# Attention keys and queries as plain high and low arrays, and scores in three 64-row passes with both components side by side

### What is the reference?

```python
h = rmsnorm(x, g_mix[i])
u = h @ w_in[i]                                  # [fourier | q | k | v]
q = u[..., ...].reshape(b, s, N_HEADS, 2, ATTN_HEAD_DIM)     # 8 heads, 2 components, 64 channels
k = u[..., ...].reshape(b, s, N_HEADS, 2, ATTN_HEAD_DIM)
...
sc = jnp.einsum('bqhcd,bkhcd->bhcqk', qi, k).astype(jnp.float32) * scale
a = jax.nn.softmax(sc + bias[None, :, None], axis=-1)
w = a[:, :, 0] - lam.astype(jnp.float32) * a[:, :, 1]
return jnp.einsum('bhqk,bkhe->bqhe', w.astype(v.dtype), v)
```

### What does the change do?

The two key arrays of a head hold the high parts of both components (part 0) and the low parts of both (part 1), each component on its own partitions. So a K step has one ACT copy and one DVE subtraction of 128x512 where it had two of each of 64x512, and QT has one ACT copy and one DVE subtraction where it had four and two. The query's high part stands once, in half the space. S of a head becomes, for each half of the keys, three passes (hi·hi, hi·lo, lo·hi), each of two 64-row matmuls, one for each component, into two banks: 12 matmuls of 64 rows. Waits and the order of steps are as before.

```diff
-        q2 = place("q2", 180 * K, [P, HEADS, 2, P], F32R)
+        q_hi = place("q_hi", 180 * K, [P, HEADS, P], F32R)
...
             def keys_hi(s):
                 c, n = s[1:]
                 act.wait_ge(*product_done(s))
-                src = turn_bank(TURN[s])
-                for i in range(2):
-                    ins = nc.scalar.copy(k2[c % 2][own[i], i, half(n)], src[own[i], :])
-                ins.then_inc(k_his, 1)
+                nc.scalar.copy(k2[c % 2][:, 0, half(n)], turn_bank(TURN[s])).then_inc(k_his, 1)
...
                 elif kind == "QT":
                     act.wait_ge(q_tp, c + 1)
                     heads = slice(4 * c, 4 * c + 4)
-                    src = tiles(bank(4 + c))
-                    for i in range(2):
-                        for rows in own:
-                            ins = nc.scalar.copy(q2[rows, heads, i, :], src[own[i], :, :])
-                    ins.then_inc(q_his, 1)
+                    nc.scalar.copy(q_hi[:, heads, :], tiles(bank(4 + c))).then_inc(q_his, 1)
...
             def keys_lo(s):
                 c, n = s[1:]
                 dve.wait_ge(k_his, K_AT[s] + 1)
-                src = turn_bank(TURN[s])
-                for i in range(2):
-                    ins = nc.vector.tensor_tensor(k2[c % 2][own[1 - i], i, half(n)], src[own[i], :],
-                                                  k2[c % 2][own[i], i, half(n)].bitcast(F32), ALU.subtract)
-                ins.then_inc(turn_read, 1)
+                lo_part(k2[c % 2][:, 1, half(n)], turn_bank(TURN[s]), k2[c % 2][:, 0, half(n)]).then_inc(turn_read, 1)
...
                 elif kind == "QT":
                     dve.wait_ge(q_his, c + 1)
                     heads = slice(4 * c, 4 * c + 4)
-                    src = tiles(bank(4 + c))
-                    for i in range(2):
-                        ins = lo_part(q_lo[own[i], heads, :], src[own[i], :, :], q2[own[i], heads, i, :])
-                    ins.then_inc(q_los, 1)
+                    lo_part(q_lo[:, heads, :], tiles(bank(4 + c)), q_hi[:, heads, :]).then_inc(q_los, 1)
...
                     head_keys = k2[c % 2]
                     for n in range(2):
-                        for i in range(2):
-                            nc.tensor.matmul(bank(2 * i + n), q2[:, c, i, :], head_keys[:, i, half(n)],
-                                             start=True, stop=False)
-                        for i, rows in enumerate(own):
-                            ins = nc.tensor.matmul(bank(2 * i + n), q_lo[rows, c, :], head_keys[rows, i, half(n)],
-                                                   start=False, stop=True)
-                            if n == 1:
-                                ins.then_inc(score_done, 1)
+                        for m, (q, part) in enumerate(((q_hi, 0), (q_hi, 1), (q_lo, 0))):
+                            for i, rows in enumerate(own):
+                                ins = nc.tensor.matmul(bank(2 * i + n), q[rows, c, :], head_keys[rows, part, half(n)],
+                                                       start=m == 0, stop=m == 2)
+                                if n == 1 and m == 2:
+                                    ins.then_inc(score_done, 1)
```

### What did one profiled run look like?

The page is one execution under the profiler, slowest core; times in us unless marked ns, Lnnn a source line. Parts: engine busy times, 40 slices in busy tenths (PEclk is TensorE's granted clock), DMA queues, the critical chain, the costliest instruction groups (busy, mean ns, idle before and its releaser), DMA issues.

```text
span 493.3 us, 6442 instructions; the slowest of 8 cores (489.3 to 493.3 us)
## 1 busy us (share of the span) xinstructions
PE 445.1 (90%) x2428; PEld 376.4 (76%) x2428; DVE 341.5 (69%) x374; ACT 270.5 (55%) x371; POOL 122.2 (25%) x85
## 2 busy tenths in 40 slices
PE   0599989599979999999999999998779989999993
PEld 0487878377779878988799878996658868878882
DVE  1689499998861365364652445545887999998995
ACT  2776567669522343254341335245657968768573
POOL 1399722514100000030000010003242333424200
PEclk9779999979989999999999999999989999999998
DMA  8950699939801101072010311749989999999941
GB/s 172 336 194 8 189 258 308 333 121 277 270 1 49 44 36 44 2 202 98 1 43 1 86 43 44 209 116 302 323 300 256 307 326 331 333 329 324 329 148 44
DMA packets 25517, 88.01 MB, mean 178 GB/s; under 512 B 3600, under 2 KB 4112, under 8 KB 25488
## 3 DMA queue, kind: packets, MB, share of 16 engines
q1 hardware_dynamic: 25488, 87.60, 57.3%
HBM read 87.07 MB, written 0.52 MB: 178 GB/s over the span
## 4 chain that ended last, share of the span: by engine, by line
PE 66%; DVE 21%; ACT 5%; issue 4%; DMA 2%; SPq 0%; POOL 0%; POOLq 0%; ACTq 0%; DVEq 0%
PE banks L972 57%; DVE w_lo L752 14%; PE banks L998 4%; ACT w_hi L604 3%; PE banks L1132 2%; DMA x_tile<-in_x_dram 2%; PE banks L1107 1%; PE banks L1110 1%; DVE h_lo L752 1%; DVE b L825 1%; DVE x_tile L765 1%; DVE probs L867 0%; DVE gu L943 0%; ACT q L664 0%; DVE k L773 0%
## 5 line engine op out<-in xcount | busy, mean ns | idle before, releaser
L752 DVE TENSOR_TENSOR w_lo<-w_raw,w_hi 128x1024 fp32r<-128x1024 f32 x119 | 186.9, 1614 | 16.2 <-ACT w_hi L604 15.7
L604 ACT CAST w_hi<-w_raw 128x1024 fp32r<-128x1024 f32 x148 | 148.1, 1050 | 18.4 <-PE banks L972 16.1
L544 POOL TENSOR_TENSOR w_lo<-w_raw,w_hi 128x1024 fp32r<-128x1024 f32 x29 | 78.5, 2707 | 154.9 <-ACT w_hi L604 154.7
L972 PE MATMUL banks<-w_hi,h_hi 128*128 128x256 f32 (+1 forms) x304 | 93.7, 308 | 1.2 <-DVE k L773 1.2
L972 PE MATMUL banks<-w_lo,h_hi 128*128 128x256 f32 (+1 forms) x304 | 92.6, 305 | 0.0
L972 PE MATMUL banks<-w_hi,h_lo 128*128 128x256 f32 (+1 forms) x304 | 92.5, 304 | 0.0
L972 PEld LDWEIGHTS banks<-w_hi,h_hi 128*128 128x128 f32 x304 | 59.4, 195 | 3.8 <-DVE k L773 1.7
L972 PEld LDWEIGHTS banks<-w_lo,h_hi 128*128 128x128 f32 x304 | 59.5, 196 | 2.0
L972 PEld LDWEIGHTS banks<-w_hi,h_lo 128*128 128x128 f32 x304 | 59.3, 195 | 2.1
L972 PE MATMUL banks<-h_hi,w_hi 128*128 128x512 f32 x128 | 51.9, 406 | 1.9 <-DVE h_lo L752 1.4
L972 PE MATMUL banks<-h_hi,w_lo 128*128 128x512 f32 x128 | 50.9, 398 | 0.0
(11 more groups left out here) (188 smaller groups left out, 766.8 us busy)
## 6 DMA issues: line engine op xcount, KB each, us to landing
w_raw<-in_stream_dram SPq DMA_DIRECT2D x148, 512.0 KB, 9.2
x_tile<-in_x_dram SPq DMA_DIRECT2D x8, 512.0 KB, 13.5
gain_mix<-in_g_mix_dram SPq DMA_DIRECT2D x1, 512.0 KB, 8.4
pos_raw<-const_pos_dram SPq DMA_DIRECT2D x1, 512.0 KB, 14.2
distance<-const_distance_dram SPq DMA_DIRECT2D x1, 512.0 KB, 4.6
gate_f<-in_b_branch_gate_dram SPq DMA_DIRECT2D x1, 512.0 KB, 6.9
gate_a<-in_b_branch_gate_dram SPq DMA_DIRECT2D x1, 512.0 KB, 7.8
x_own<-in_x_dram SPq DMA_DIRECT2D x1, 512.0 KB, 5.2
```

Of the source, the lines that this page charges most:

```text
L544: nc.gpsimd.tensor_tensor(w_lo_buf[slot(i)][:], w_raw[slot(i)][:], w_hi_buf[i % HI_SLOTS][:].bitcast(F32), ALU.subtract)\
L604: nc.scalar.copy(w_hi_buf[i % HI_SLOTS][:], w_raw[slot(i)][:]).then_inc(w_hi, 1)
L752: return nc.vector.tensor_tensor(dst, src, hi.bitcast(F32), ALU.subtract)
L972: ins = nc.tensor.matmul(out_ap, a, b, start=first and q == 0, stop=last and q == 2)
```

### How long did it take before?

| what | number |
|---|---|
| time, median of 3 | 493.95 us (493.35 to 530.81) |
| the profiled execution: span of the slowest core | 493.3 us (cores 489.3 to 493.3) |
| busy share of the span | PE 90%, PEld 76%, DVE 69%, ACT 55%, POOL 25% |
| the chain that ended last, by engine | PE 66%, DVE 21%, ACT 5%, issue 4%, DMA 2% |
| L626, ACT cast of keys, 64x512 | 32 of 581 ns mean, 18.6 us |
| L773, DVE subtraction of keys, 64x512 | 32 of 689 ns mean, 22.0 us |
| from 50 to 118 us | PE busy 59.92, DVE 57.26, ACT 47.27 of 68 us |
| from 150 to 190 us | PE busy 40.00, DVE 17.88, ACT 14.72 of 40 us; granted clock 1.00 |

### Did it help?

The kernel now needs 1.2% less time.

The changed kernel took 488.19 us (median of 4 runs) where the kernel before took 494.06 us in the same comparison: ratio 0.988, 95% interval 0.9866 to 0.9893, so 5.9 us or 1.2% less. The forecast was 490.5 us, with a range of 486.5 to 495.

A forecast was written before the change was run, and what follows sets the result against it. From about 139 to 327 us PE alone bounds the chain; before that it passes between DVE, ACT and PE. 493.95 less 1 us (scores) and 2.5 us (copies) gives about 490.5 us, range 486.5 to 495.

The forecast's parts named there:

- The copies: Early key and query steps, before the PE-bound stage: fewer copies and subtractions gain 2 to 3.5 us, counted as 2.5.
- The scores: Heads in the PE-bound stage: six 64-row pairs at 0.3 us make a head 1.9 us, gaining about 1 us.
- The way to 497 us: Scores on PE: each 64-row pair drains, costing 0.43 us; head 2.6 us, eight heads lose 4, early gain shrinks to 1.
- The later stages: Stages after those changed: they start earlier and keep their length.

### Why was the prediction right, and which terms were too small?

The time fell from 494.06 to 488.19 us, by 5.9 us; forecast were 3.5 us, and 488.19 lies in the stated range of 486.5 to 495. That range also holds the time before, so lying in it says little; the two terms of the sum, copies and scores, have to be judged singly. The main cause is two gains that add. About 3 us come from copies with half the instructions in the stages before attention, and 2.0 us from scores on PE that change the number of rows once a head instead of twice. Another 0.6 us appear in the last stage, where a short stretch of low clock falls at another place.

**The copies: right.** The forecast was 2 to 3.5 us from the early key and query steps, counted as 2.5, and nothing from the later ones. The stretch from the first keys to the first transposed attention weights averaged 96.9 us in two kernels with the old copies and 93.9 in six with new early copies, 3.0 us less, and 3.6 between the two kernels themselves. With the old copies put back alone the kernel took 491.8 us. With them put back only in the 12 later key steps, the attention stage (from the first transposed weights to the last head's scores) took 170.51 us against 170.50, although ACT and DVE worked about 7 and 8 us more there (12 times 0.58 and 0.69): that stage lies on PE alone. The gain is the instruction count: a copy or subtraction of 64x512 takes 0.58 or 0.69 us, one of 128x512 the same. Of the 2.5 us that the first query step saves its engines, 1.75 show on core 6 (3.79 to 2.04 us), because DVE is still at a weight chunk when the one cast ends: the part that the prediction let DVE's other work hide. What the early keys gave and what the queries gave, no run separates.

**The scores: the mechanism was half seen, and the term half its size.** The prediction read a lone pair of 64-row matmuls, 0.43 us, as the stream of 512 columns and two changes of row count, and asked what a pair costs behind another pair: 0.23 us, with a head of 1.6 us, or 0.33, with 2.0 to 2.1. It took 0.3 between them, put a head at 1.9 where it had been 2.07, and counted 1 us over the heads. The step that fell short is that middle value. Pairs follow one another at 0.23 us, as full matmuls do, and a head takes 1.59 us. What is saved is a change of row count, which the sum did not price by itself. Counted in steps of 0.226 us, a head has six either way: four full matmuls and two pairs before, six pairs after. With the step ahead that is 7 x 0.226 = 1.58 us. The kernel before took 2.30 us from the matmul ahead of a head to the first one behind it, so going to 64 rows and back twice cost 0.72 us; the changed kernel took 1.91, so once costs 0.33. With the old 128-row matmuls kept but grouped, so that a head goes to 64 rows and back once, it took 1.88 us, the attention stage was 170.47 us against 170.50 with the change and 172.51 before, and the kernel took 488.6 us. So the shape of the scores gains nothing by itself; one round of row changes less does. A wait of matmuls that add to the same bank is not the cause: in the changed kernel each pair adds to the banks of the pair before it, at 0.23 us. The stage holds six heads. In the median of the cores three of them save 0.38 us each (2.29 to 1.91), and three, which stand between transposes, 0.26 (2.19 to 1.93): 1.9 of the 2.0 us.

The Trainium skill, TensorEngine Tiling (Array Packing), section Key Properties, states that changing the tiling mode drains the TensorE. The traces agree, and here a round to 64 rows and back costs about 0.35 us.

**What would have made it slower: did not happen.** The way to 497 us was that each pair drains before the next and costs 0.43 us. Pairs follow each other at 0.23 us instead. That rests on two matmuls at once: with all 12 matmuls on the same 64 partitions a head took 3.29 us, the attention stage 178.41 us, and the kernel 496.8 us.

**The later stages: 0.6 us from the place of a low-clock stretch.** The prediction let them keep their length. From the last scores to the end it was 183.0 us before and 182.5 after, unrounded 0.6 less. In each kernel PE waits twice, some 43 and some 52 us behind the last scores (2.7 and 2.5 us before, 2.6 and 0.8 after), and behind one of these waits its granted clock falls to 0.50, the lower of its two levels (1.2 GHz), over a short stretch. One window of the profile before (core 4) and one after (core 6) show it. A line gives the window, its length, the busy times of PE, PEld, DVE, ACT and POOL, the granted clock, and two figures of DMA:

```profile
364.20:367.60 3.40, 3.40 (x10) 2.63 (x9) 2.74 (x3) 1.04 (x1) 0.34 (x1) 0.50 0.67 252
349.20:352.60 3.40, 3.40 (x10) 2.62 (x9) 3.40 (x4) 3.13 (x4) 1.14 (x1) 0.50 0.94 369
```

The chain of waits at the same places, before and after:

```profile
363.59 4.63 PE banks L972 x12
...
349.64 6.73 DVE w_lo L745 x4
```

Before, the low clock lies behind the second wait, where the chain is on PE, and the matmuls in it start 0.43 us apart instead of 0.23. After, it lies behind the first, where the chain is on DVE (from 348.24 to 357.40 us) and hides it. The cost goes with the place also where the scores are the same. With the late key copies put back alone, the one core with the low clock behind the second wait took 183.4 us from the last scores to the end, and the other seven 182.4 to 182.6. In the kernel before, the two cores with it behind the first wait took 181.7 and 182.6 us, and the other six averaged 183.3. (One more core shows no such difference: in the kernel with both components on the same 64 rows, 182.9 us against 182.4 to 182.9.) It lies behind the second wait on 14 of 16 cores with scores that change rows twice a head, and on 2 of 48 with the other scores; why, no run shows. So these 0.6 us are not work that was saved.

### What carries over to other kernels?

Where PE mixes matmuls of 64 and 128 rows, count the changes of row count before the matmuls: grouping the 64-row ones behind the 128-row ones gave the same 2 us as the new form. Copies split by partition halves cost one full copy each (0.58 us for 64x512, 0.59 for 128x512), so a layout that keeps both halves on their own partitions halves the work of ACT and DVE, and that is worth time only in stages whose chain passes through them. A lone instruction's distance to the next one also holds the change between the two kinds, so read a steady step from a run of equal ones. And before a small difference far behind the change is put down to it, compare where the granted clock is low in each kernel.

### What did the runs show of the hardware that was not expected?

Matmuls on different row groups need not be neighbours. With three matmuls on partitions 0 to 63 ahead of three on 64 to 127, the trace shows matmuls starting in pairs, at 173.29, 173.63 and 173.86 us, and a head took 1.59 us as with the two groups in turn. The trace does not name the rows, but with all twelve on partitions 0 to 63 none paired and a head took 3.29 us, so the partner must be on the other rows.

On core 6, a part of DVE's time moved between instructions without being saved, where DVE works beside POOL. There the product L825 took 1.22 us before; after the change the same product (L814), with POOL's chunk subtraction running at its start, took 2.00, and the one after it 1.23 where it had taken 0.68. The timelines of DVE and POOL before:

```profile
85.03 3.05 DVE L752 TENSOR_TENSOR w_lo<-w_raw,w_hi 128x1024 fp32r<-128x1024 f32 x1
88.01 1.22 DVE L825 TENSOR_TENSOR b<-ut,mask 128x512 f32<-128x512 f32 x1
89.15 0.68 DVE L826 TENSOR_TENSOR mixed<-ut,mask 128x512 f32<-128x512 f32 x1
...
84.62 2.38 POOL L544 TENSOR_TENSOR w_lo<-w_raw,w_hi 128x1024 fp32r<-128x1024 f32 x1 [3.46 <-ACT w_hi L604]
```

The timelines of DVE and POOL after:

```profile
83.10 1.21 DVE L745 TENSOR_TENSOR w_lo<-w_raw,w_hi 128x1024 fp32r<-128x1024 f32 x1
85.12 2.00 DVE L814 TENSOR_TENSOR b<-ut,mask 128x512 f32<-128x512 f32 x1 [0.81 <-ACT ut L691]
87.04 1.23 DVE L815 TENSOR_TENSOR mixed<-ut,mask 128x512 f32<-128x512 f32 x1
...
83.85 2.72 POOL L544 TENSOR_TENSOR w_lo<-w_raw,w_hi 128x1024 fp32r<-128x1024 f32 x1 [4.63 <-ACT w_hi L604]
86.53 1.19 POOL L577 TENSOR_TENSOR chan_lo<-chan_raw,chan_hi 128x256 fp32r<-128x256 f32 x1
```

Before, the chunk subtraction ahead of these products ran beside POOL's instead (3.05 us, where it took 1.21 after). Starting DVE's work earlier changed which of its instructions met POOL's. The three together took 4.95 us before and 4.44 after. How much of the early gain this costs on all cores was not measured.
